# Dense products of a three-block transformer kernel: tiles taken in pairs, each term to one PSUM bank and then to the other

**Trace summary.** One profiled execution on the slowest core, in us unless ns is written; L12 is line 12 of the kernel. 1 busy time (PEld: TensorE's weight loads), 2 busy tenths in 40 slices (PEclk: granted clock), 3 DMA queues, 4 the chain that ended last, 5 costly groups with the idle time before them and its releaser, 6 DMA issues.

```text
span 1987.3 us, 23142 instructions
## 1 busy us (share of the span) xinstructions
PE 1882.5 (95%) x9010; PEld 1498.6 (75%) x9010; DVE 925.7 (47%) x1675; ACT 645.1 (32%) x1171; POOL 738.0 (37%) x326
## 2 busy tenths in 40 slices
PE   7899889999999998998899999999899999999997
PEld 6577657778787886776677877878688888887786
DVE  4578762324141436697724533425621124339374
ACT  4533442312121245333433121212423343443212
POOL 5232333434444443222334545445323224234242
PEclk9998799999999999998999999999899999999999
DMA  7214001232222232111014343342052222322211
GB/s 214 64 64 159 22 1 43 85 106 84 89 101 84 80 86 77 64 64 43 1 43 160 95 169 129 104 169 84 20 186 85 64 64 83 110 64 86 84 64 43
DMA packets 104442, 170.90 MB, mean 86 GB/s; under 512 B 21615, under 2 KB 39431, under 8 KB 103208
## 3 DMA queue, kind: packets, MB, share of 16 engines
q1 hardware_dynamic: 103320, 169.79, 26.1%
q10 hardware_dynamic: 1040, 0.00, 0.0%
HBM read 166.56 MB, written 7.93 MB: 88 GB/s over the span
## 4 chain that ended last, share of the span: by engine, by line
PE 81%; DVE 12%; issue 2%; ACT 2%; POOL 1%; DMA 0%; SPq 0%; DVEq 0%; ACTq 0%
PE G L1966 23%; PE G L1968 23%; PE G L1967 22%; PE S L2221 2%; PE G L2258 2%; PE S L1027 1%; PE S L1001 1%; PE G L2240 1%; DVE select L1803 1%; PE S L2011 1%; POOL prob L1266 1%; PE G L2205 1%; DVE work L1636 1%; DVE turn L1600 1%; DVE top L1635 1%
## 5 line engine op out<-in xcount | busy, mean ns | idle before, releaser
L1257 POOL TENSOR_TENSOR w_lo<-raw,w_hi 128x1024 fp32r<-128x1024 f32 x272 | 675.5, 2505 | 1101.3 <-ACT w_hi L1294 742.3
L1966 PE MATMUL G<-h_hi,w_hi 128*128 128x512 f32 x896 | 361.0, 403 | 6.1 <-DVE X L1897 6.1
L1294 ACT ACTIVATE w_hi<-raw 128x2048 fp32r<-128x2048 f32 x96 | 183.8, 1914 | 561.1 <-PE G L1968 561.1
L1967 PE MATMUL G<-h_lo,w_hi 128*128 128x512 f32 x896 | 355.0, 396 | 0.0
L1968 PE MATMUL G<-h_hi,w_lo 128*128 128x512 f32 x896 | 354.8, 396 | 0.0
L1966 PE MATMUL G<-w_hi,h_hi 128*128 128x512 f32 (+2 forms) x704 | 283.1, 402 | 2.3 <-DVE line L1628 1.4
L1967 PE MATMUL G<-w_lo,h_hi 128*128 128x512 f32 (+2 forms) x704 | 273.3, 388 | 0.0
L1968 PE MATMUL G<-w_hi,h_lo 128*128 128x512 f32 (+2 forms) x704 | 273.2, 388 | 0.0
L1966 PEld LDWEIGHTS G<-h_hi,w_hi 128*128 128x128 f32 x896 | 169.0, 189 | 51.6 <-DVE X L1897 8.7
L1968 PE MATMUL G<-w_hi,u_lo 128*128 128x512 f32 x512 | 204.4, 399 | 0.0
L1967 PE MATMUL G<-w_lo,u_hi 128*128 128x512 f32 x512 | 201.8, 394 | 0.0
(11 more groups left out here) (313 smaller groups left out, 2266.7 us busy)
## 6 DMA issues: line engine op xcount, KB each, us to landing
raw<-in_w_in_dram SPq DMA_DIRECT2D x40, 1024.0 KB, 5.4
raw<-in_w_up_dram SPq DMA_DIRECT2D x32, 1024.0 KB, 5.3
raw<-in_w_down_dram SPq DMA_DIRECT2D x32, 1024.0 KB, 5.0
raw<-in_w_out_dram SPq DMA_DIRECT2D x12, 1024.0 KB, 5.0
w_ada<-in_w_ada_dram SPq DMA_DIRECT2D x4, 3072.0 KB, 12.0
skew_scratch<-line_scratch SPq DMA_DIRECT2D x1, 4608.0 KB
raw<-in_w_in_dram SPq DMA_DIRECT2D x8, 512.0 KB, 4.3
raw<-in_w_in_dram SPq DMA_DIRECT2D x4, 832.0 KB, 6.8
```

Source lines behind the costliest of these rows:

```text
L1257: ins = pool.tensor_tensor(w_lo[:, c % SPLIT_SLOTS, part], raw[:, c % RAW_SLOTS, part], w_hi[:, c % SPLIT_SLOTS, part].bitcast(F32), ALU.s ...
L1294: act.activation(w_hi[:, c % SPLIT_SLOTS], raw[:, c % RAW_SLOTS], ACT.Copy).then_inc(high_ready, 1)
L1966: pe.matmul(dst, a_hi, b_hi, start=first, stop=False)
L1967: pe.matmul(dst, a_hi, b_lo, start=False, stop=False)
```

**Old kernel.**

| what | before |
|---|---|
| median of 3 runs (lowest to highest) | 1992.71 us (1992.09 to 1994.77) |
| the profiled execution's own time | 1989.13 us |
| its span in the profile | 1987.3 us |
| mean granted TensorE clock (share of full speed) | 0.973 |
| TensorE matmul busy | 1882.5 us, 95%, 9010 matmuls |
| TensorE weight load busy | 1498.6 us, 75%, 9010 loads |
| VectorE, ScalarE, GpSimd busy | 925.7, 645.1 and 738.0 us |

**Task.**

```python
for l in range(2):
    h = rms_norm(x, norm1[l])
    proj = h @ w_in[l]                     # 1024 x 2764
    ...                                    # four attentions
    x = x + mixed @ w_out[l]               # 1024 x 1024
    h2 = rms_norm(x, norm2[l])
    x = x + jnp.square(jax.nn.relu(h2 @ w_up[l])) @ w_down[l]   # 1024 x 4096, 4096 x 1024
x = rms_norm(x, final_norm)
# second block
h = rmsnorm(x, norm_g) * (1.0 + scale[:, None]) + shift[:, None]
proj = h @ w_in_2                          # 1024 x 7680
...                                        # dilated attentions, pooling
x = x + gate[:, None] * (merged @ w_out_2)
return rmsnorm(x, final_g)
```

**Patch.**

`product` now takes the tiles in pairs, (0, 1) and (2, 3). For each block of K it issues high by high to the one bank and then to the other, then high by low to both, then low by high to both: 24 matmuls for a pair, the two banks taking turns. Both banks of a pair are handed over behind the pair's last matmuls, and ScalarE's drains in the jobs that host steps stand behind the pair as well. The first half of a job waits for both banks of a pair before it starts it. Hosted steps come two after each block of K of a pair.

```diff
--- before.py
+++ after.py
@@ -323,6 +323,8 @@
 HIDDEN_UNITS = 2 * TT
 LAYER_HIDDEN = FFN_GROUPS * HIDDEN_UNITS
 UNITS_CREDIT, PAIR_CREDIT, IDX_CREDIT = TT, 2, 4
+
+PRODUCT_PAIRS = ((0, 1), (2, 3))
 ROOTS_ROUND = 3
 
 
@@ -713,12 +715,12 @@
                 for pos in range(32):
                     if pos == 15:
                         ahead(job, 0)
-                    if pos >= 16 and pos % 4 == 3:
-                        t = pos // 4 - TT
-                        if t == 0 and job in put_out:
-                            act.wait_ge(o_drained, OV0 + put_out[job] + PAIR_CREDIT)
-                        act.wait_ge(bank_filled, unit2(job) + t + 1)
-                        act.activation(dst[:, t, :], G[:, t, :], ACT.Copy).then_inc(bank_drained, 1)
+                    if pos >= 16 and pos % 8 == 7:
+                        for t in PRODUCT_PAIRS[pos // 8 - 2]:
+                            if t == 0 and job in put_out:
+                                act.wait_ge(o_drained, OV0 + put_out[job] + PAIR_CREDIT)
+                            act.wait_ge(bank_filled, unit2(job) + t + 1)
+                            act.activation(dst[:, t, :], G[:, t, :], ACT.Copy).then_inc(bank_drained, 1)
                     for _ in range(HOSTED2[job].get(pos, 0)):
                         next(steps2)
                 ahead(job, 1)
@@ -1438,8 +1440,9 @@
                     for pos in range(32):
                         if pos == 15:
                             ahead(job, 0)
-                        if pos >= 16 and pos % 4 == 3:
-                            rows_out(job, pos // 4 - TT, rows_parts(job, pos // 4 - TT))
+                        if pos >= 16 and pos % 8 == 7:
+                            for t in PRODUCT_PAIRS[pos // 8 - 2]:
+                                rows_out(job, t, rows_parts(job, t))
                         for _ in range(HOSTED[job].get(pos, 0)):
                             next(steps)
                     ahead(job, 1)
@@ -1974,19 +1977,25 @@
                     if inputs_ready:
                         inputs_ready(half)
                     pe.wait_ge(low_ready, number + (half + 1 + RAW_SLOTS))
-                    for t in range(TT):
+                    for pair in PRODUCT_PAIRS:
                         if half == 0:
-                            pe.wait_ge(bank_drained, unit + (t + 1))
+                            pe.wait_ge(bank_drained, unit + (pair[-1] + 1))
                         for kk in range(HALF_K):
-                            ins = three(G[:, t, 0:n], *operands(t, half * HALF_K + kk, half, kk),
-                                        half == 0 and kk == 0, half == 1 and kk == HALF_K - 1)
-                            if kk == HALF_K - 1:
-                                if half:
+                            parts = [operands(t, half * HALF_K + kk, half, kk) for t in pair]
+                            first, last = half == 0 and kk == 0, half == 1 and kk == HALF_K - 1
+                            for t, (a_hi, a_lo, b_hi, b_lo) in zip(pair, parts):
+                                pe.matmul(G[:, t, 0:n], a_hi, b_hi, start=first, stop=False)
+                            for t, (a_hi, a_lo, b_hi, b_lo) in zip(pair, parts):
+                                pe.matmul(G[:, t, 0:n], a_hi, b_lo, start=False, stop=False)
+                            for t, (a_hi, a_lo, b_hi, b_lo) in zip(pair, parts):
+                                ins = pe.matmul(G[:, t, 0:n], a_lo, b_hi, start=False, stop=last)
+                                if last:
                                     ins.then_inc(bank_filled, 1)
-                                elif t == TT - 1:
-                                    ins.then_inc(half_used, 1)
+                            if half == 0 and kk == HALF_K - 1 and pair == PRODUCT_PAIRS[-1]:
+                                ins.then_inc(half_used, 1)
                             if hosted:
-                                hosted(16 * half + HALF_K * t + kk)
+                                for n_host in range(2):
+                                    hosted(16 * half + HALF_K * pair[0] + 2 * kk + n_host)
                     if half == 0 and between:
                         between()
 
@@ -2278,7 +2287,7 @@
                 pe.wait_ge(o_drained, item0 + (NI - 1 + PAIR_CREDIT))
 
                 def last_bank_free(pos):
-                    if pos == 3 * HALF_K - 1:
+                    if pos == 2 * HALF_K - 1:
                         pe.wait_ge(o_drained, item0 + (NI + PAIR_CREDIT))
 
                 for j in range(2):
```

**Estimate beforehand.** TensorE was taken to bound the kernel (busy 95% of the span); late drains of 4.5, 3.0, 1.5 and 2.6 us made 11.6 us, cut to 8 to 9 us for weight splits, giving 2001 us, range 1993 to 2007.

**After the run.** Run time went up by 0.74%.

| what | before | after |
|---|---|---|
| median of 5 runs each, in turn on one chip | 1992.09 us (1989.2 to 1994.77) | 2005.76 us (2003.45 to 2010.35) |
| ratio, 95% interval | | 1.0074 (1.0055 to 1.0093) |
| profiled execution, its span | 1989.13, 1987.3 us | 2010.35, 2008.5 us |
| mean granted TensorE clock of the profiled execution | 0.973 | 0.964 |

A forecast was written before the change was run, and what follows sets the result against it.

The forecast's parts named there:

- alternating the banks gains nothing: TensorE's dense products: pitch across banks 0.24 us, inside a bank 0.23 us, so nothing that alternating would shorten.
- The strongest way to the other side: Dense products: steady alternation hides about 0.02 us of each of some 6,300 matmuls, 125 us, to 1868 us; faster 13%.
- each all-drained wait gets a second drain: Where TensorE waits for all four banks: one more drain, 0.75 us; six feed-forward group starts make 4.5 us.
- The 3.0 us for the norms and layer ends: Two output projections and two layer ends: a like drain more at each, 3.0 us.
- The branch products: Branch products: about 0.5 us each, estimated; 1.5 us together with the two attention starts.
- the attention starts: Two attention starts: about 0.5 us each, estimated; 1.5 us together with the branch products.
- The end: Kernel end, paced by VectorE's chain at 3.87 us a tile: first tile filled eleven matmuls later, 2.6 us.
- The cut to 8 or 9 us: Whole kernel: weight splits hide some of the 11.6 us of added drains, so 8 to 9 us is taken.
- the boundary terms: Added drains at group starts, projections, layer ends, attention starts, branch products and kernel end: together 11.6 us.

**Why the prediction was right.**

Main cause: the change moves drains behind a pair of tiles, and that costs where other work stands behind them. 5.9 us by the traces lie at the places where TensorE waits for all four banks and at the end of the kernel, and 7.6 us in the two jobs behind the index job (the first projection of a layer, whose rows feed the top-k selection), where ScalarE drains two banks ahead of the index steps that TensorE hosts, small pieces of that selection placed between its matmuls. With the affected products taken one tile at a time again and the hosted steps after every three matmuls, the other 50 still alternating, the kernel took 1990.64 us against 1992.91 us: nothing of the 13.7 us was left. With single tiles only ahead of the waits for all four banks and at the end it took 0.24% more than the kernel before, instead of 0.74%. The split into 5.9 and 7.6 us is read from the traces; differences between the kernels' times are uncertain by some 4 us and do not confirm it as closely.

Point by point:

- That alternating the banks gains nothing was right. A change of bank in the old trace cost the same 0.23 us as no change, and that carried over to steady alternation: 22.17 us a product in both. The strongest way to the other side, 0.02 us hidden in each of some 6,300 matmuls, a figure that no row gave, did not happen at all. With the old order of matmuls and only the drains late, the kernel took 2003.28 us, 0.54% over before; with the alternation and the steps after every three matmuls, 2005.26 us, 0.55% over before.
- That each all-drained wait gets a second drain was right, its size was not. A second drain was counted in full, 0.75 us. It cost 0.42 us at a group start, 2.5 us for six instead of 4.5. The even bank is complete a matmul earlier, and two drains back to back take 1.41 us where a single one takes 0.75 us. The step that failed is that serial drains were added as if both began with the last matmul.
- The 3.0 us for the norms and layer ends were mostly wrong: the second norm of each layer starts 0.36 us later, and both layer ends stay where they were (gaps of 6.76 and 25.66 us in both kernels). At the first of them, in the trace after, both drains of the last pair are over at 722.68 us (1.41 us from 721.27), but ScalarE is still splitting the next weights (1.92 us from 721.51) and starts the norm's next step only at 723.33. At the second, ScalarE splits for 1.91 us from 1432.73 and starts its next step at 1434.55. The branch products cost 0.25 us instead of 0.5; the attention starts can't be read, as the granted clock moves that stretch more.
- The end was right: 2.6 us forecast, 2.39 us measured.
- The sum of these was 11.6 us, and they came to 5.9 us. The cut to 8 or 9 us was justified by weight splits that would hide some. Splits do so at the two layer ends; the 2.0 us too many at the group starts come from the overlap of the drains.
- What was missed: ScalarE's own order. The diff moves its drains from behind every tile to behind every second one, and in the job behind the index job a drain is 1.28 us of squares and copies. TensorE was taken to be held up only by its own waits for banks. It hosts index steps that ScalarE must first work off, and the extra drain stands ahead of them: 1.3 us in that job of the first layer and 1.3 us in the next job of both layers. With this alone put into the old kernel it took 1996.66 us against 1992.91 us, and its trace is 4.6 us longer in these jobs.
- In the second layer that job lost more, 3.75 us. The late drains of the index job pushed a VectorE copy into a GpSimd instruction (below), worth 2.0 us of it. TensorE stood idle in that job for 1.2 us before and 3.5 us after; the other 1.4 us are its own busy time, 22.6 us at a granted clock of 1.00 before and 24.1 us at 0.94 after. With ScalarE's late drains in this job alone, in the old kernel, the copy took its 0.18 us and the job lost only 0.85 us.

So the direction and the time (2001 us forecast, 2005.76 us measured, in the range) were right for half the reasons: the boundary terms were twice too large, and the terms in the hosted jobs, as large again, were missing. That terms counted too large stood in for terms that were missing, and so put 2001 us near the measured time, was luck.

Not settled is how much goes through the granted clock. The changed kernel's five executions show 0.964 to 0.969, those of the kernel before beside the experiments 0.966 to 0.976. In the profiled executions that is 2 x (1 - 0.964) x 2008.5 = 145 us at the lower of the two levels, 1.2 GHz, against 2 x (1 - 0.973) x 1987.3 = 107 us. Part of it passes while TensorE waits anyway and costs nothing, and runs of one kernel differ as much. The alternation is not what lowers the clock: with 50 products alternating and the late drains gone, it was 0.973 in the mean of twelve executions, beside 0.971 in the kernel before.

**What to carry to other kernels.**

Before changing the order in which a resource is filled, look in the old trace for the change of order that is already there: the pitch across two tiles told beforehand that there was nothing to gain here. Handing over later can cost wherever something waits for all buffers, here less than a full drain each (0.42 us of 0.75) and nothing where other work ended later; and it can cost on the draining engine's own queue, where the drain now stands ahead of work that the bottleneck engine waits for; go through each engine's program and not only through the waits of the bottleneck. Where pairs are wanted for another reason, take single tiles in the products ahead of a full stop and in those whose drain precedes hosted work.

**What the runs showed of the hardware.**

A VectorE copy of 32 columns took 2.20 us where it had taken 0.18 us. VectorE and GpSimd, second layer, after:

```profile
753.75 2.20 DVE L1790 COPY w_idx<-rows_idx 128x32 f32<-128x32 f32 x1
755.86 0.41 DVE L1791 COPY k_idx<-rows_idx 128x512 f32<-128x512 f32 x1
```

```profile
753.46 5.04 POOL L1259 TENSOR_TENSOR w_lo<-raw,w_hi 128x1024 fp32r<-128x1024 f32 x2 [4.06 <-ACT w_hi L1296]
```

Before:

```profile
750.97 0.18 DVE L1787 COPY w_idx<-rows_idx 128x32 f32<-128x32 f32 x1
```

```profile
751.12 4.94 POOL L1257 TENSOR_TENSOR w_lo<-raw,w_hi 128x1024 fp32r<-128x1024 f32 x2 [4.50 <-ACT w_hi L1294]
```

After, GpSimd's pair of instructions started 0.29 us ahead of the copy, and the copy ended when about half of the pair was over (5.04 / 2 = 2.5 us); before, the copy started first and was not held. In the second layer of all five kernels with the index job paired or drained in pairs GpSimd started first, by 0.13 to 0.31 us, and the copy took 2.20 to 2.24 us; in the three without, the copy started first and took 0.18 us. The Trainium skill, "SBUF — State Buffer", section "SBUF: two separate sides", says that a VectorE instruction in a 2-port mode and a GpSimd one contend for a shared port pair, an exclusive lock which whoever starts first keeps for its whole instruction. The 2.20 us behind GpSimd agree with it, though no row shows the mode of the copy. A shift of 0.3 us in a chain cost 2 us here.
